# x loaded straight into the projection's accumulators, its last two column blocks interleaved by tiles

**Profile.** One profiled execution on the slowest core, in us unless ns is written; L12 is line 12 of the kernel. 1 busy time (PEld: TensorE's weight loads), 2 busy tenths in 40 slices (PEclk: granted clock), 3 DMA queues, 4 the chain that ended last, 5 costly groups with the idle time before them and its releaser, 6 DMA issues.

```text
span 2690.6 us, 29967 instructions; the slowest of 8 cores (2636.7 to 2690.6 us)
## 1 busy us (share of the span) xinstructions
PE 1717.7 (64%) x9484; PEld 829.1 (31%) x9484; DVE 1132.2 (42%) x2400; ACT 757.9 (28%) x1593; POOL 253.3 (9%) x328
## 2 busy tenths in 40 slices
PE   1259977888868988888526445655574647565520
PEld 1225443444334444433222112322231323222210
DVE  4253423445556676755852112222131223122248
ACT  3314533444445444530341111111120111111113
POOL 0000000000010000000001101211120212111100
PEclk9579989889999999999758877878787878787865
DMA  8994899989897566696648999999999999999985
GB/s 220 176 187 103 154 132 122 133 110 141 115 146 139 103 118 126 103 133 141 130 133 160 222 182 166 221 175 226 173 215 175 217 173 219 170 234 185 189 279 223
DMA packets 60151, 448.75 MB, mean 167 GB/s; under 512 B 22496, under 2 KB 22496, under 8 KB 30304
## 3 DMA queue, kind: packets, MB, share of 16 engines
q0 software_dynamic: 44688, 387.82, 79.8%
q1 hardware_dynamic: 15312, 59.02, 7.1%
HBM read 901.09 MB, written 112.20 MB: 377 GB/s over the span
## 4 chain that ended last, share of the span: by engine, by line
PE 38%; DMA 33%; DVE 12%; issue 6%; another core or an unknown queue 5%; ACT 4%; SPq 1%; POOL 1%; DVEq 0%; ACTq 0%; POOLq 0%
PE ps L652 12%; DMA ring<-ew_gate 10%; DMA ring<-ewc 7%; PE ps L1100 5%; PE ps L1085 4%; PE ps L1079 4%; DMA ring<-ew_down,oix 3%; DMA ring<-ew_down 2%; PE ps L929 2%; DMA xr<-x_own 2%; DMA wada<-w_ada 2%; DVE rec L1807 2%; PE ps L984 2%; PE ps L969 2%
## 5 line engine op out<-in xcount | busy, mean ns | idle before, releaser
L1100 PE MATMUL ps<-ring,hidT 128*128 128x512 bf16 x752 | 218.7, 456 | 202.7 <-DMA ring<-ew_down 166.2
L1085 PE MATMUL ps<-ring,xgT 128*128 128x512 bf16 x752 | 223.0, 463 | 192.4 <-DMA ring<-ew_up 167.5
L2031 DVE TENSOR_TENSOR hid<-ps,sgt 128x512 bf16<-128x512 f32 x47 | 32.5, 691 | 645.5 <-PE ps L1085 645.5
L1403 ACT ACTIVATE xgT<-ps,modsT 128x128 bf16<-128x128 bf16 x376 | 136.2, 467 | 426.6 <-PE ps L1070 426.6
L1079 PE MATMUL ps<-ring,xgT 128*128 128x512 bf16 x752 | 191.7, 413 | 79.0 <-DMA ring<-ew_gate 61.4
L2042 DVE SCALAR_TENSOR_TENSOR yt<-ps,gsl,G 128x512 f32<-128x512 f32 x188 | 136.4, 747 | 208.8 <-PE ps L1100 205.3
L1357 ACT ACTIVATE pt<-ps 128x512 bf16<-128x512 f32 x288 | 164.8, 599 | 164.7 <-PE ps L970 137.8
L1411 ACT ACTIVATE sgt<-ps 128x512 f32<-128x512 f32 x47 | 28.1, 597 | 587.1 <-PE ps L1079 587.1
L1085 PEld LDWEIGHTS ps<-ring,xgT 128*128 128x128 bf16 x752 | 84.1, 115 | 328.7 <-issue 278.3
L1100 PEld LDWEIGHTS ps<-ring,hidT 128*128 128x128 bf16 x752 | 80.6, 113 | 325.7 <-issue 281.1
L1079 PEld LDWEIGHTS ps<-ring,xgT 128*128 128x128 bf16 x752 | 77.8, 105 | 187.2 <-issue 114.4
(11 more groups left out here) (376 smaller groups left out, 2645.6 us busy)
## 6 DMA issues: line engine op xcount, KB each, us to landing
ring<-ew_gate POOLq DMA_DIRECT2D x24, 2048.0 KB, 21.9
ring<-ew_up POOLq DMA_DIRECT2D x24, 2048.0 KB, 25.4
ring<-ew_down POOLq DMA_DIRECT2D x24, 2048.0 KB, 37.3
ring<-ewc POOLq DMA_DIRECT2D x24, 2048.0 KB, 36.6
wlate<-w_late POOLq DMA_DIRECT2D x16, 2048.0 KB, 13.6
wada<-w_ada POOLq DMA_DIRECT2D x16, 1024.0 KB, 23.5
ewc<-ew_gate POOLq DMA_DIRECT2D x8, 2048.0 KB, 42.2
ewc<-ew_up POOLq DMA_DIRECT2D x8, 2048.0 KB, 50.1
```

Of the source, the lines that this page charges most:

```text
L1085: m = e.matmul(ps[3][:, :], lhsT=xgT[n % 2][:, kc, :], rhs=ring[r][:, kc, :], start=(kc == 0), stop=(kc == 15))
L1100: m = e.matmul(ps[5 + q % 3][:, :], lhsT=hidT[n % 2][:, fc, :], rhs=view(ring[r], fc * 2048 + nb_ * 512, [[1, 512]]), start=(fc == 0), sto ...
L1403: a(e.activation(out=xgT[n % 2][:, kc, :], in_=psb[0][:, kc * 128:(kc + 1) * 128], func=AF.Identity, scale=modsT[:, 3, kc:kc + 1], bias=mo ...
```

**Starting point.**

| | before |
|---|---|
| measured time, median of three | 2701.53 us |
| span of the profiled execution, slowest core | 2690.6 us |
| spans of the eight cores | 2636.7 to 2690.6 us |
| mean granted TensorE clock of that core | 0.832 |
| TensorE busy | 1717.7 us (64%) |
| VectorE busy | 1132.2 us (42%) |
| ScalarE busy | 757.9 us (28%) |
| chain that ended last | PE 38%, DMA 33%, DVE 12% |

**Reference program.**

```python
mix = jnp.concatenate([ret, from_heads(att)], -1) @ w_o
h = layer_norm(DEEPNORM_ALPHA * x + mod_x[2][:, None] * mix, ln1_w, ln1_b)
y = moe(modulate(h, mod_x[3], mod_x[4]))      # top-1 of 4 groups, top-2 of its 8 experts
x_out = layer_norm(DEEPNORM_ALPHA * h + mod_x[5][:, None] * y, ln2_w, ln2_b)
```

**Modification.** Whole rows of x are loaded into the accumulators `acc[t]` instead of slices into `xr`; VectorE updates each block in place. The three first rows are asked for before attention ends. The last two column blocks are worked through in an order that interleaves them by tiles, so that the norm of tile 0 comes after 21 blocks and not after 25. The buffers of the norm rows (`nb`, `sqj`) and some accumulators lie elsewhere, which leaves the fourth ring buffer free when the projection ends: four units are asked for there and the fifth after the last layer norm. The router's weights come from DRAM already laid out by partition. VectorE writes its half of the first token tile before it computes the overflow table.

```diff
--- before.py
+++ after.py
@@ -45,6 +45,18 @@
 
 CAST = (3, 7, 11, 15, 19, 23, 27, 31)
 SEQ = tile_order()
+
+
+def projection_order():
+
+    order = [(cb, t) for cb in range(2) for t in range(8)] + [(2, t) for t in range(4)] + [(3, 0), (3, 1)]
+    for t in range(4, 8):
+        order += [(2, t), (3, t - 2)]
+    return order + [(3, 6), (3, 7)]
+
+
+F_ORDER = projection_order()
+F_PLACE = {key: n for n, key in enumerate(F_ORDER)}
 SLOT = [x if what == "expert" else 32 + x for what, x in SEQ]
 
 
@@ -167,7 +179,7 @@
     ln1_b = din("ln1_b", [1, D])
     ln2_w = din("ln2_w", [1, D])
     ln2_b = din("ln2_b", [1, D])
-    w_rt = din("w_rt", [D, 36])
+    w_rt = din("w_rt", [128, 16 * 36])
     b_rt = din("b_rt", [1, 36])
     ew = {k: din("ew_" + k, [ROWS, 2048]) for k in KINDS}
     ident_in = din("ident", [128, 128])
@@ -304,8 +316,7 @@
     SHL2 = [tile("shl2_%d" % i, kb_of["SF0"] + 2 * i, [2, 512]) for i in range(2)]
     rec = tile("rec", kb_of["SB0"], [512], F32)
     wo = [tile("wo%d" % i, 155 - 16 * i, [16, 512]) for i in range(2)]
-    acc = [tile("acc%d" % t, kb, [2048], F32) for t, kb in enumerate((171, 179, 187, 195, 113, 121, 129, 33))]
-    xr = [tile("xr%d" % i, 105 + 2 * i, [512], F32) for i in range(2)]
+    acc = [tile("acc%d" % t, kb, [2048], F32) for t, kb in enumerate((171, 195, 129, 179, 187, 113, 121, 33))]
     tmpo = [tile("tmpo%d" % i, 109 + 2 * i, [512], F32) for i in range(2)]
     DEST = tile("dest", kb_of["sbc"], [NTILE], U32)
     TOK = tile("tok", kb_of["sbc"] + 0.25, [NTILE], U32)
@@ -317,8 +328,8 @@
     shs = tile("shs", kb_of["mtmp0"], [2, 16])
     L1B = tile("L1B", 41, [2048], F32)
     L1W = tile("L1W", 49, [2048], F32)
-    nb = [tile("nb%d" % i, 155 + 4 * i, [2048]) for i in range(3)]
-    sqj = tile("sqj", 167, [2048])
+    nb = [tile("nb%d" % i, kb, [2048]) for i, kb in enumerate((105, kb_of["XiF"], kb_of["MT"]))]
+    sqj = tile("sqj", 203, [2048])
     nT = [tile("nT%d" % i, kb_of[n], [16, 128]) for i, n in enumerate(("SF0", "SB0"))]
     BST = tile("bst", kb_of["sbc"] + 2.625, [8, 4, 6], F32)
     LGT = tile("LGT", 203, [8, 36], F32)
@@ -363,8 +374,9 @@
         names = ["pe", "act", "dve", "pool"]
         names += ["d_ident", "d_tb", "d_small", "d_cT", "d_LG", "d_rr", "d_rmw", "d_rmo", "d_gw", "d_wc", "d_kv", "d_qg", "d_wcq",
                   "d_wqr", "d_wqn", "d_wkv", "d_G1", "d_G2", "d_L1", "d_L2", "d_wr", "d_brt", "d_wk0", "d_wk1", "d_wv0", "d_wv1"]
-        names += ["d_wada%d" % i for i in range(4)] + ["d_xt%d" % i for i in range(8)] + ["d_xo0", "d_xo1", "d_late0", "d_late1", "d_wo0", "d_wo1", "d_xr0", "d_xr1",
+        names += ["d_wada%d" % i for i in range(4)] + ["d_xt%d" % i for i in range(8)] + ["d_xo0", "d_xo1", "d_late0", "d_late1", "d_wo0", "d_wo1",
                   "d_out", "d_h2_0", "d_h2_1", "d_h2_2", "d_y0", "d_y1", "d_xg0", "d_xg1", "d_cast"]
+        names += ["d_xa%d" % i for i in range(8)]
         names += ["d_ring%d" % i for i in range(5)] + ["d_yy%d" % i for i in range(8)]
         S = {n: st.enter_context(nc.semaphore("s_" + n)) for n in names}
         at, up = C.at, C.up
@@ -515,20 +527,18 @@
                                      in_=yt[n % 2][:, :], in_offset=None, bounds_check=last_choice, oob_is_err=False
                                      ).then_inc(S[s], up(s, "y", n, by=16))
 
-            e.wait_ge(S["pe"], at("pe", "bias"))
-            for i in range(2):
-                e.memset(xg[i][:, :], 0.0).then_inc(S["pool"], up("pool", "xg0", i))
             e.wait_ge(S["pe"], at("pe", "F", 3, 7))
             load(0, 0)
             load(0, 1)
             load(0, 2)
+            load(1, 0)
             e.wait_ge(S["dve"], at("dve", "h1b", 7))
-            e.wait_ge(S["act"], at("act", "h2sq", 7))
+            load(1, 1)
             e.wait_ge(S["pe"], at("pe", "Ft", 7, 1))
             for t in (5, 6, 7):
                 e.wait_ge(S["d_h2_%d" % (t % 3)], at("d_h2_%d" % (t % 3), "h2", t))
-            load(1, 0)
-            load(1, 1)
+            for i in range(2):
+                e.memset(xg[i][:, :], 0.0).then_inc(S["pool"], up("pool", "xg0", i))
             e.wait_ge(S["pool"], at("pool", "xg0", 1))
             e.wait_ge(S["dve"], at("dve", "tok"))
             gather(0)
@@ -586,18 +596,21 @@
             e.dma_start(out=G1[:, :], in_=bass.AP(b_ada, 2 * 2048, [[0, 128], [1, 2048]])).then_inc(S["d_G1"], 16)
             e.dma_start(out=G2[:, :], in_=bass.AP(b_ada, 5 * 2048, [[0, 128], [1, 2048]])).then_inc(S["d_G2"], 16)
             e.wait_ge(S["pe"], at("pe", "Ev", 7, 4))
-            e.dma_start(out=wrf[:, :, :], in_=bass.AP(w_rt, 0, [[36, 128], [128 * 36, 16], [1, 36]])).then_inc(S["d_wr"], 16)
-            for n in range(32):
-                cb, t = divmod(n, 8)
-                if n == 0:
-                    e.wait_ge(S["pe"], at("pe", "pv", 15, 17))
-                if n >= 2:
-                    e.wait_ge(S["dve"], at("dve", "F2", n - 2))
-                s = "d_xr%d" % (n % 2)
-                e.dma_start(out=xr[n % 2][:, :], in_=x_own.ap()[t * 128:(t + 1) * 128, cb * 512:(cb + 1) * 512]).then_inc(S[s], up(s, "xr", n, by=16))
-                if n == 0:
-                    e.dma_start(out=L1W[:, :], in_=bass.AP(ln1_w, 0, [[0, 128], [1, 2048]])).then_inc(S["d_L1"], 16)
-                    e.dma_start(out=L1B[:, :], in_=bass.AP(ln1_b, 0, [[0, 128], [1, 2048]])).then_inc(S["d_L1"], 16)
+            e.dma_start(out=row(wrf, 576), in_=laid_out(w_rt, 0, 576)).then_inc(S["d_wr"], 16)
+            def load_x(t):
+                s = "d_xa%d" % t
+                e.dma_start(out=acc[t][:, :], in_=x_own.ap()[t * 128:(t + 1) * 128, :]).then_inc(S[s], up(s, "xa", by=16))
+
+            for t in range(3):
+                load_x(t)
+            e.wait_ge(S["pe"], at("pe", "pv", 15, 17))
+            for t in (3, 4):
+                load_x(t)
+            e.wait_ge(S["dve"], at("dve", "sum", 15, 16))
+            for t in (5, 6, 7):
+                load_x(t)
+            e.dma_start(out=L1W[:, :], in_=bass.AP(ln1_w, 0, [[0, 128], [1, 2048]])).then_inc(S["d_L1"], 16)
+            e.dma_start(out=L1B[:, :], in_=bass.AP(ln1_b, 0, [[0, 128], [1, 2048]])).then_inc(S["d_L1"], 16)
             for t in range(8):
                 e.wait_ge(S["act"], at("act", "h2n", t))
                 e.dma_start(out=h2d.ap()[t * 128:(t + 1) * 128, :], in_=nb[t % 3][:, :]).then_inc(S["d_h2_%d" % (t % 3)], up("d_h2_%d" % (t % 3), "h2", t, by=16))
@@ -999,24 +1012,23 @@
             e.wait_ge(S["act"], at("act", "Dmix", 3, 1))
             e.wait_ge(S["dve"], at("dve", "mix", 15))
             e.wait_ge(S["dve"], at("dve", "lateD", 15))
-            for cb in range(4):
-                e.wait_ge(S["d_wo%d" % (cb % 2)], at("d_wo%d" % (cb % 2), "wo", cb))
-                for t in range(8):
-                    n = cb * 8 + t
-                    if n == 16:
-                        e.wait_ge(S["dve"], at("dve", "F1", 13))
-                        e.wait_ge(S["dve"], at("dve", "shl"))
-                        for half, shift in enumerate((SHH, SHL)):
-                            for kc in range(16):
-                                m = e.matmul(ps[5][:, 0:36], lhsT=shift[:, kc, :], rhs=wr[:, kc, :], start=(half == 0 and kc == 0), stop=(half == 1 and kc == 15))
-                        m.then_inc(S["pe"], up("pe", "bias"))
-                    if n == 21:
-                        e.wait_ge(S["dve"], at("dve", "bias"))
-                    elif n >= 8:
-                        e.wait_ge(S["dve"], at("dve", "F1", n - 8))
-                    for kc in range(16):
-                        m = e.matmul(ps[n % 8][:, :], lhsT=mixT[:, kc, t * 128:(t + 1) * 128], rhs=wo[cb % 2][:, kc, :], start=(kc == 0), stop=(kc == 15))
-                    m.then_inc(S["pe"], up("pe", "F", cb, t))
+            for n, (cb, t) in enumerate(F_ORDER):
+                if t == 0:
+                    e.wait_ge(S["d_wo%d" % (cb % 2)], at("d_wo%d" % (cb % 2), "wo", cb))
+                if n == 16:
+                    e.wait_ge(S["dve"], at("dve", "F1", 13))
+                    e.wait_ge(S["dve"], at("dve", "shl"))
+                    for half, shift in enumerate((SHH, SHL)):
+                        for kc in range(16):
+                            m = e.matmul(ps[5][:, 0:36], lhsT=shift[:, kc, :], rhs=wr[:, kc, :], start=(half == 0 and kc == 0), stop=(half == 1 and kc == 15))
+                    m.then_inc(S["pe"], up("pe", "bias"))
+                if n == 21:
+                    e.wait_ge(S["dve"], at("dve", "bias"))
+                elif n >= 8:
+                    e.wait_ge(S["dve"], at("dve", "F1", n - 8))
+                for kc in range(16):
+                    m = e.matmul(ps[n % 8][:, :], lhsT=mixT[:, kc, t * 128:(t + 1) * 128], rhs=wo[cb % 2][:, kc, :], start=(kc == 0), stop=(kc == 15))
+                m.then_inc(S["pe"], up("pe", "F", cb, t))
 
             def router(t):
                 e.wait_ge(S["act"], at("act", "nT", t, 1))
@@ -1854,16 +1866,16 @@
 
```

(35 more changed lines are left out.)

**Estimate beforehand.** The prediction took the DMA engines to bound the expert stage, and the projection and norms to set its start. Terms of 8, 5, 8 and 2 us summed to 23 us less, 2679 us, range 2660 to 2699 us.

**Outcome.** About level: a run takes 0.46% more time than it did.

The changed kernel is slower: its ratio to the kernel before is 1.0046, interval 1.0026 to 1.0065, or 12 us of 2702.72 us. The ratio is taken from fast runs alone, without those in which one die shows a lower clock; the medians of all 18 runs each, 2711.34 us against 2702.72 us, are 8.6 us apart. The forecast was 2679 us, between 2660 and 2699 us. The span of the profiled execution is 2702.2 us, on core 4 as before.

A forecast was written before the change was run, and what follows sets the result against it.

The forecast's parts named there:

- Nothing should be added later.: After the projection and norms: no later cost offsets the 23 us gained in all.
- the way to the other side: Norm rows' stores: early loads saturate DMA, stalling ScalarE and the gather; 43 us against 23 us, 2722 us; slower 0.05.
- The late slice of x: Projection's column blocks: a 21.3 us wait, hidden behind a norm step of about 8.1 us, goes; about 8 us back.
- the interleaved blocks: Last column blocks: norms start four blocks, 14 us, earlier, but VectorE must fit those blocks between norms; 5 us net.
- The early waits: Projection's start: contiguous router weights and x in place; only 8 us counted, as five x rows are asked for late.
- The first token tile: Before the experts: the tile's tokens, moved ahead of the overflow table, give 2 us.
- The shift passes to the end: Expert stage: DMA-bound, it should pass the first expert's earlier start on to the kernel's end.

**Why the prediction was wrong.**

It forecast 23 us less, 2679 us, and the kernel took 12 us more, ratio 1.0046 (1.0026 to 1.0065).

**The main cause.** The weights of the experts come in units of 2 MB through a ring of five buffers. The change asks for four units as soon as the projection ends and for the fifth after the last layer norm, where the kernel before asked for three and sent two after the norm rows were stored. The two extra loads, 4 MB, run on the DMA engines at the same time as those stores. On core 4 a 512 KB store beside unit loads took 26.6 us at the median in the kernel before and 27.1 us in the changed one (its first six), and 2.7 us once the loads had landed. What changed is how many stores stand beside loads: three of eight before, seven of eight after. ScalarE has three buffers for these rows, they came back late, and it waited 24.1 us for them instead of 9.3 us (20.9 against 9.4 us in the mean of eight cores). The routing needs the last norm row, and the gather of the first expert tile follows 34 us behind that row in every kernel measured; it came 106.0 us after the last projection block instead of 98.9 us (mean of eight cores). With those two loads alone put back behind the stores the distance is 86.0 us and the kernel is faster than before, ratio 0.9938 (0.9908 to 0.9969); with one of them put back it is 96.5 us and the ratio 1.0004. The Trainium skill says in "DMA: Bandwidth & Descriptors", section "Issuing engines are not separate DMA queues", that transfers started by different engines run on the same 16 DMA engines and interleave. The trace agrees: SyncE's stores took 2.7 us with no load beside them and 27.1 us beside GpSimd's loads.

**"Nothing should be added later."** This is the step that failed. The prediction had seen that an early load buys little, because the ring is full before the experts start in either kernel: true, in the 28 us before the first gather on core 4 the changed kernel's DMA engines stood at a share of 0.00. It took this for a load that costs nothing. The DMA share before the start is not spare time as long as a transfer on the path needs it. The evidence lay in a row that it did quote, a 256 KB slice of x that took 21.3 us beside the first unit loads: the norm rows' stores, twice that size each, stand beside the same loads. It was written down as the way to the other side, with 43 us for two such waits and a chance of 0.05. That mechanism came true at a smaller size, and deserved much more.

**The late slice of x, 8 us, and the interleaved blocks, 5 us.** The prediction counted 8 us for a late slice that is no longer waited for, and 5 us for the norms' earlier start. With the early loads neither reached the end. The first norm row does come 5.5 us earlier against the last block, as forecast, but ScalarE's waits for stores are 11.5 us longer, and the last norm row comes 7.2 us later. With the plain order put back beside the early loads, the first norm row came 5.7 us later, yet the first gather only 1.1 us later (107.1 against 106.0 us), and the kernel was no faster or slower than the changed one (1.0054, 1.0020 to 1.0088, against 1.0046). With the two loads held the last norm row comes 12.8 us earlier than before (51.8 against 64.6 us), close to the 13 us of the two terms. But the parts are not quite the ones forecast: the first norm row comes 5.6 us earlier, and ScalarE's waits for stores are 8.2 us shorter (1.2 against 9.4 us). The second had not been foreseen. SyncE no longer has to ask for the last slices before it sends the first norm rows, which leave 1.1 us after the first unit load instead of 13.8 us after it, on core 4. The size of the slice's term was luck in part. The 21.3 us and the 8.1 us of a norm step from which it was worked out leave 13 us and not 8, and the 21.3 us are a transfer's time from issue to landing. VectorE stood idle for the last slices for 5.3 us on core 4:

```profile
1330.04 0.69 DVE L1866 SCALAR_TENSOR_TENSOR acc<-xr,tmpo 128x512 f32<-128x512 f32 x1 [0.93 <-DMA xr<-x_own]
1342.90 0.69 DVE L1866 SCALAR_TENSOR_TENSOR acc<-xr,tmpo 128x512 f32<-128x512 f32 x1 [4.38 <-DMA xr<-x_own]
```

In the mean of eight cores it was 8.0 us. What the slices and the order each bring was not measured alone.

**The early waits, 8 us.** The prediction counted on 8 us from the waits at the projection's start, for the router weights and for x. These did not come. From the projection's start to the matmul of the router's bias, which waits for VectorE's work on the fourteenth block, it took 72.9 us before and 71.2 us after (mean of eight cores), and on core 4, the slowest, 69.6 and 75.2 us. In the four kernels that share this start and differ only behind it the mean was 73.0 to 75.2 us. The wait for the router weights did shrink, from 21.5 to 6.5 us on core 4. But VectorE then waited 35.7 us for whole rows of x, where it had waited 30.3 us for slices. The eight 1 MB rows took 63.7 us at the median from issue to landing beside the casts of weights, with the DMA engines at a share of 0.96, and though the first three were asked for at about 1146 us, VectorE could use the first only at 1210.94 us; in the kernel before it used its first slice at 1211.06 us. Asking early for more bytes through a full set of DMA engines gave nothing; a wait for slices turned into a wait for rows.

**The first token tile, 2 us.** The prediction gave 2 us for writing the first tile's tokens ahead of the overflow table. It held: from the first gather to the third, 16.8 us against 19.1 us.

**The shift passes to the end.** The prediction had the expert stage pass an earlier or later start on to the kernel's end. It held in sign, and roughly in size. On the two slowest cores, 0 and 4, the third gather came 8.0 and 15.8 us later after the projection's start than before (250.2 and 257.7 us against 242.2 and 241.9 us), and the kernel was 12 us slower. With the two loads held it came 8 us earlier there, against 17 us less time (0.0062 of 2702.7 us); with the fifth alone held 1.5 us earlier, against 1 us more; with all five held 26 us later, against 19 us more; with the plain order 14 us later, against 15 us more.

**What stays open.** Between the cores of a single profiled run the start of the projection differs by up to 40 us and the span by up to 98 us. So the distances above explain the sign of the ratios and nearly their order, not each microsecond: with the two loads held the kernel gained 17 us, between 8 and 25 us by the interval, on a shift of 8 us of its two slowest cores. What the x rows would bring if they were asked for beside fewer casts was not tried, and neither was the new way of loading x with the plain order and the two loads held.

**What to carry to other kernels.**

Before you move a prefetch earlier, list the transfers that the critical path needs in the same stretch; a prefetch that its consumer could have had in time from the old place has nothing to win here, and it can hold them up. Ask for bulk after the small transfers of the path, but not so late that the next small one stands behind it: with three units asked for before the stores and two behind them the ratio was 0.9938, with all five asked for before the last stores 1.0046, and with all five behind the stores 1.0070. When several gains end in one wait, such as the recycling of a buffer, look whether that wait has moved before you add them up. And do not take the length of a transfer for the time that an engine waited for it: the slice of 21.3 us cost VectorE 4.4 us.

**What the runs showed of the hardware.**

- A gather of 128 rows on GpSimd's queue took 35.6 us when it was asked for 27 us after five 2 MB loads on that queue. With two of the five asked for 27 us before it and the other three 84 us before, the median of the first two gathers on core 4 was 7.6 us. The trace doesn't tell apart whether the queue's order or the shared DMA engines weigh more.
- A 512 KB store from SyncE's queue took 2.7 us at the median with no unit load beside it, and eight to ten times that beside 2 MB loads from GpSimd's queue, whether three of them had been asked for or four: 26.6 us (the first three stores of the kernel before), 21.9 us (the first three with two units held) and 27.1 us (the first six of the changed kernel), all on core 4. How many loads had been asked for set how long this lasted: the changed kernel's first four landed 18.0, 32.1, 45.9 and 60.3 us after they were asked for. The Trainium skill, "DMA: Bandwidth & Descriptors", section "Queues, rings and completion order", says that a DMA engine takes its queues in turn, a packet at a time. By that rule a store shares and does not stand behind all the loads. The trace agrees so far: the first two stores of the changed kernel landed after 22.5 us at the median, while the third and the fourth unit were still on their way.
